# A triangular inverse kept as two diagonal 64x64 blocks until its last merge

## The edit

For chunks of 128 tokens, the working tiles hold only the two diagonal 64x64 blocks: rows 0 to 63 those of block 0 and rows 64 to 127 those of block 1, both in columns 0 to 63 (`W = 64`). Each head's product becomes two of 64x64, from rows 0 to 63 into PSUM partitions 0 to 63 and from rows 64 to 127 into partitions 64 to 127. Transposing block 1 is a product with the identity (two passes). A mask of `bm` becomes one VectorE operation per block; other VectorE and ScalarE operations on these tiles have 192 elements a partition instead of 384. The blocks live in columns 64 to 127 of `pw`, which is called `td`. The last merge computes only the 64x64 block below the diagonal, without a mask, and ScalarE copies the two diagonal blocks into the full `tt_`. The chunk of 32 tokens keeps its single block.

```diff
-GDN_TB = Table(..., ("diag", P), ("diag_t", P), ("off", 3, P), ("seq", NS))
+GDN_TB = Table(..., ("diag", 64), ("diag_t", 64), ("off", 2, 64), ("eye", 64), ("seq", NS))
...
+        def diagonal(R):
+            return (((0, 64), (64, P)), 64) if R == P else (((0, R),), R)
+        inverse_of = lambda R: pw[:, :, 64:P] if R == P else tt_
...
+            def turn(to, t, r0, r1):
+                if r0:
+                    return mm(to, t, ident[r0:r1, r0:r1], start=True, stop=True)
+                return pe.transpose(to, t, ident[r0:r1, r0:r1])
...
-                        pe.transpose(bank(BA_[x])[0:R, y], bm[0:R, h, 0:R], ident[0:R, 0:R])
+                        for r0, r1 in blocks:
+                            turn(bank(BA_[x])[r0:r1, W * (h - h0):W * (h - h0 + 1)], bm[r0:r1, h, r0:r1], r0, r1)
...
+                def in_blocks(x, pair, lhs, rhs):
+                    h0, h1 = HALVES[x]
+                    for h in range(h0, h1):
+                        for r0, r1 in blocks:
+                            last = mm(bank(pair[x])[r0:r1, W * (h - h0):W * (h - h0 + 1)], lhs[r0:r1, h, 0:W],
+                                      rhs[r0:r1, h, 0:W], start=True, stop=True)
+                    return last
...
+                def lower(x, pair, lhs, rhs, rows):
+                    h0, h1 = HALVES[x]
+                    for h in range(h0, h1):
+                        last = mm(bank(pair[x])[0:W, W * (h - h0):W * (h - h0 + 1)], lhs[rows, h, 0:W], rhs[rows, h, 0:W],
+                                  start=True, stop=True)
                     return last
                 for k in range(squares):
                     for x in range(2):
                         pe.wait_ge(inv_dve[x], n[x].dve)
-                        product(x, BA_, sub(pwt), sub(pw), R, R).then_inc(inv_pe[x], 1)
+                        in_blocks(x, BA_, pwt, pw).then_inc(inv_pe[x], 1)
...
-                            turned(x, pw).then_inc(inv_pe[x], 1)
+                            turned(x, pw, blocks).then_inc(inv_pe[x], 1)
...
-                        product(x, BC, sub(pw), sub(tt_), R, R).then_inc(inv_pe[x], 1)
+                        in_blocks(x, BC, pw, td).then_inc(inv_pe[x], 1)
                 for k in range(merges):
...
-                        product(x, BA_, sub(pw), sub(tt_), R, R).then_inc(inv_pe[x], 1)
-                        turned(x, tt_).then_inc(inv_pe[x], 1)
+                        if k < merges - 1:
+                            in_blocks(x, BA_, pw, td).then_inc(inv_pe[x], 1)
+                            turned(x, td, blocks).then_inc(inv_pe[x], 1)
+                        else:
+                            lower(x, BA_, bm, td, slice(W, P)).then_inc(inv_pe[x], 1)
+                            turned(x, td, blocks[0:1]).then_inc(inv_pe[x], 1)
...
-                        product(x, BC, sub(tn), sub(zz), R, R).then_inc(inv_pe[x], 1)
+                        if k < merges - 1:
+                            in_blocks(x, BC, tn, zz).then_inc(inv_pe[x], 1)
+                        else:
+                            lower(x, BC, tn, zz, slice(0, W)).then_inc(inv_pe[x], 1)
+                            n[x].act += 1
...
                 for x in range(2):
                     pe.wait_ge(inv_dve[x], n[x].dve)
+                    pe.wait_ge(inv_act[x], n[x].act)
...
-                        out(x, zz, BA_, R, R).then_inc(inv_act[x], 1)
+                        out(x, zz, BA_, W, R if k < merges - 1 else W).then_inc(inv_act[x], 1)
+                    if k == merges - 1:
+                        for x, (h0, h1) in enumerate(HALVES):
+                            for r0, r1 in blocks:
+                                last = f(tt_[r0:r1, h0:h1, r0:r1], inverse_of(R)[r0:r1, h0:h1, :], ACT.Copy)
+                            last.then_inc(inv_act[x], 1)
...
+            dve.memset(tt_[64:P, :, 0:64], 0.0)
...
+                def masked(x, mask):
+                    h0, h1 = HALVES[x]
+                    for r0, r1 in blocks:
+                        last = tt(pw[r0:r1, h0:h1, 0:W], bm[r0:r1, h0:h1, r0:r1],
+                                  mask[r0:r1, 0:W].unsqueeze(1).to_broadcast([r1 - r0, 3, W]), ALU.mult)
+                    return last
...
+                        if k < merges - 2:
+                            masked(x, GC["off"][:, k + 1, :])
                         if k < merges - 1:
-                            tt(half(pw, x), half(bm, x), heads(GC["off"][:, k + 1, :], 3), ALU.mult)
-                        add(tt_, BC, x).then_inc(inv_dve[x], 1)
+                            add(td, BC, x).then_inc(inv_dve[x], 1)
+                        else:
+                            h0, h1 = HALVES[x]
+                            ts(tt_[0:W, h0:h1, W:P], from_bank(BC, x, W)[0:W], -1.0, None, ALU.mult).then_inc(inv_dve[x], 1)
```

More of the change, by code:

```diff
@@ L73 @@
                  ("head", 36), ("over", NSLC // 2, NSLC), ("drop", NSLC // 2), ("pair", ROWS))
-GDN_TB = Table(("cum", P), ("cum_s", TS), ("all_s", TS), ("mask", P), ("mask_s", TS), ("diag", P), ("diag_t", P),
-               ("off", 3, P), ("seq", NS))
+GDN_TB = Table(("cum", P), ("cum_s", TS), ("all_s", TS), ("mask", P), ("mask_s", TS), ("diag", 64), ("diag_t", 64),
+               ("off", 2, 64), ("eye", 64), ("seq", NS))
 def view(ap, *shape):
@@ L1442, in product @@
                 return last
+            def turn(to, t, r0, r1):
+                if r0:
+                    return mm(to, t, ident[r0:r1, r0:r1], start=True, stop=True)
+                return pe.transpose(to, t, ident[r0:r1, r0:r1])
             for ci, (R, cols, squares, merges) in enumerate(CHUNKS):
+                blocks, W = diagonal(R)
                 kT = lambda h: gproj[:, GK + h, cols]
@@ L1482, in pe_gdn, with turned @@
                     n[x].dve += 1
-                def turned(x, t):
+                td = inverse_of(R)
+                def in_blocks(x, pair, lhs, rhs):
                     h0, h1 = HALVES[x]
                     for h in range(h0, h1):
-                        last = pe.transpose(bank(BB[x])[0:R, R * (h - h0):R * (h - h0 + 1)], t[0:R, h, 0:R], ident[0:R, 0:R])
+                        for r0, r1 in blocks:
+                            last = mm(bank(pair[x])[r0:r1, W * (h - h0):W * (h - h0 + 1)], lhs[r0:r1, h, 0:W],
+                                      rhs[r0:r1, h, 0:W], start=True, stop=True)
+                    return last
+                def turned(x, t, some):
+                    h0, h1 = HALVES[x]
+                    for h in range(h0, h1):
+                        for r0, r1 in some:
+                            last = turn(bank(BB[x])[r0:r1, W * (h - h0):W * (h - h0 + 1)], t[r0:r1, h, 0:W], r0, r1)
+                    return last
[4 more added lines that the diff above has]
+                                  start=True, stop=True)
                     return last
@@ L1609, in act_gdn @@
                         act.wait_ge(inv_pe[x], n[x].pe)
-                        out(x, pw, BA_, R, R).then_inc(inv_act[x], 1)
+                        out(x, pw, BA_, W, R).then_inc(inv_act[x], 1)
                         n[x].pe += 1 if k == squares - 1 else 2
@@ L1693, in dve_gdn @@
             dve.wait_ge(conv_stored, 32)
+            dve.memset(tt_[64:P, :, 0:64], 0.0)
             for ci, (R, cols, squares, merges) in enumerate(CHUNKS):
-                heads = lambda t, k=3: t[0:R, 0:R].unsqueeze(1).to_broadcast([R, k, R])
+                blocks, W = diagonal(R)
+                td = inverse_of(R)
+                heads = lambda t: t[0:R, 0:W].unsqueeze(1).to_broadcast([R, 3, W])
+                own_blocks = lambda t, x: t[0:R, HALVES[x][0]:HALVES[x][1], 0:W]
+                def masked(x, mask):
[3 more added lines that the diff above has]
+                                  mask[r0:r1, 0:W].unsqueeze(1).to_broadcast([r1 - r0, 3, W]), ALU.mult)
+                    return last
                 half = lambda t, x: t[0:R, HALVES[x][0]:HALVES[x][1], 0:R]
@@ L1711, in dve_gdn @@
                     dve.wait_ge(bm_ready, 2 * ci + x + 1)
-                    tt(half(pw, x), half(bm, x), heads(GC["diag"]), ALU.mult)
+                    masked(x, GC["diag"])
                 for x in range(2):
                     dve.wait_ge(tr_done, 2 * ci + x + 1)
-                    own(tt(half(pwt, x), from_bank(BA_, x), heads(GC["diag_t"]), ALU.mult))
-                    tt(half(tt_, x), half(pwt, x), heads(ident), ALU.add).then_inc(inv_dve[x], 1)
+                    own(tt(own_blocks(pwt, x), from_bank(BA_, x, W), heads(GC["diag_t"]), ALU.mult))
+                    tt(own_blocks(td, x), own_blocks(pwt, x), heads(GC["eye"]), ALU.add).then_inc(inv_dve[x], 1)
                     n[x].dve += 1
@@ L1731, in add @@
                 def add(t, pair, x):
-                    return tt(half(t, x), half(t, x), from_bank(pair, x), ALU.add)
+                    return tt(own_blocks(t, x), own_blocks(t, x), from_bank(pair, x, W), ALU.add)
                 for k in range(squares):
@@ L1738, in dve_gdn @@
```

(16 more changed lines are left out.)

## The computation

```python
A = jnp.where(strict, jnp.einsum('nbhid,nbhjd->nbhij', kb, k) * decay, 0.0)
rhs = jnp.concatenate([v * beta[..., None], kb * jnp.exp(gc)[..., None]], axis=-1)
sol = lax.linalg.triangular_solve(A, rhs, left_side=True, lower=True, unit_diagonal=True)
u, w = sol[..., :DV], sol[..., DV:]
...
def step(S, xs):
    v_new = uc - jnp.einsum('bhck,bhkv->bhcv', wc, S)
    o = ... + jnp.einsum('bhij,bhjv->bhiv', qkc, v_new)
    S = S * jnp.exp(gl)[..., None] + jnp.einsum('bhck,bhcv->bhkv', kc * jnp.exp(gl - gcc)[..., None], v_new)
    return S, o
S, o = lax.scan(step, S0.astype(f32), (q, k, u, w, gc, qk))
```

## The kernel as it stood

| | |
|---|---|
| time, median of 3 | 1928.94 us |
| lowest of 3 | 1928.65 us |
| profiled execution, its own time | 1928.75 us |
| span of that execution in the profile | 1927.0 us |
| TensorE matmul busy | 1856.8 us (96%) |
| VectorE busy | 1043.2 us (54%) |
| ScalarE busy | 515.5 us (27%) |
| share of TensorE in the chain that ended last | 88% |
| all products by the helper at L1440, busy | 111.7 us |
| mean granted TensorE clock | 0.979 |

### One profiled run, no edit

One profiled execution on the slowest core, in us unless ns is written; L12 is line 12 of the kernel. 1 busy time (PEld: TensorE's weight loads), 2 busy tenths in 40 slices (PEclk: granted clock), 3 DMA queues, 4 the chain that ended last, 5 costly groups with the idle time before them and its releaser, 6 DMA issues.

```text
span 1927.0 us, 26939 instructions
## 1 busy us (share of the span) xinstructions
PE 1856.8 (96%) x10298; PEld 1505.3 (78%) x10298; DVE 1043.2 (54%) x2354; ACT 515.5 (27%) x1290; POOL 39.1 (2%) x48
## 2 busy tenths in 40 slices
PE   8999999999899999999999999999899999999997
PEld 7778555788688888888877787888768888888886
DVE  5440777766654454454446675565665545445434
ACT  2222777344312122000003523433331222110000
POOL 0000000000010000000010000000001000000001
PEclk9999999999899999999999999999989999999998
DMA  6524000666342222222242122100111222222211
GB/s 254 213 101 135 1 1 1 188 204 201 135 161 79 75 88 88 81 73 88 88 158 102 52 66 76 73 1 1 42 66 66 70 84 88 88 72 82 88 66 47
DMA packets 59904, 175.35 MB, mean 91 GB/s; under 512 B 6529, under 2 KB 39442, under 8 KB 46338
## 3 DMA queue, kind: packets, MB, share of 16 engines
q1 hardware_dynamic: 58050, 162.94, 25.3%
q0 software_dynamic: 1728, 10.70, 1.5%
HBM read 164.88 MB, written 12.93 MB: 92 GB/s over the span
## 4 chain that ended last, share of the span: by engine, by line
PE 88%; ACT 5%; DVE 5%; issue 2%; DMA 0%; POOL 0%; DVEq 0%; SPq 0%; ACTq 0%; POOLq 0%
PE psum L1890 60%; PE psum L1440 5%; PE psum L926 4%; ACT sbuf L816 2%; PE psum L771 1%; PE psum L751 1%; PE psum L1868 1%; PE psum L1967 1%; PE psum L655 1%; PE psum L1486 1%; PE psum L1544 1%; PE psum L1973 1%; PE psum L2041 1%; PE psum L1561 1%; PE psum L733 1%
## 5 line engine op out<-in xcount | busy, mean ns | idle before, releaser
L1890 PE MATMUL psum<-sbuf 128*128 128x272 f32 x5152 | 1199.9, 394 | 4.5 <-ACT sbuf L2182 1.4
L1890 PEld LDWEIGHTS psum<-sbuf 128*128 128x128 f32 x5152 | 975.3, 190 | 217.6 <-issue 12.4
L1440 PE MATMUL psum<-sbuf 128*128 128x128 f32 (+3 forms) x828 | 111.7, 281 | 16.3 <-DVE sbuf L1716 7.5
L2132 ACT ACTIVATE sbuf<-sbuf 128x544 f32<-128x544 f32 x32 | 20.8, 649 | 396.9 <-DVE sbuf L2491 387.5
L1440 PEld LDWEIGHTS psum<-sbuf 128*128 128x128 f32 (+3 forms) x828 | 99.5, 192 | 25.7 <-DVE sbuf L1716 9.5
L2370 DVE TENSOR_TENSOR sbuf<-sbuf 128x512 f32<-128x512 f32 x92 | 63.4, 689 | 72.9 <-PE psum L1890 72.7
L2374 DVE TENSOR_TENSOR sbuf<-sbuf 128x512 f32<-128x512 f32 x92 | 63.8, 693 | 52.0 <-PE psum L1890 50.2
L926 PEld LDWEIGHTS psum<-sbuf 128*128 128x128 f32 x672 | 77.4, 189 | 8.6 <-issue 7.7
L926 PE MATMUL psum<-sbuf 128*128 128x128 f32 x672 | 82.7, 277 | 0.0
L2218 ACT ACTIVATE sbuf<-psum 128x272 f32<-128x272 f32 x32 | 12.7, 398 | 192.0 <-PE psum L1890 192.0
L1603 ACT ACTIVATE sbuf<-psum 128x384 f32<-128x384 f32 (+2 forms) x76 | 36.2, 478 | 103.7 <-PE psum L1440 87.7
(11 more groups left out here) (416 smaller groups left out, 2061.4 us busy)
## 6 DMA issues: line engine op xcount, KB each, us to landing
sbuf<-in_w SPq DMA_DIRECT2D x100, 1024.0 KB, 4.9
sbuf<-in_pages SPq DMA_DIRECT2D x256, 128.0 KB, 2.6
sbuf<-in_mcache SPq DMA_DIRECT2D x2, 4096.0 KB, 16.3
sbuf<-in_win SPq DMA_DIRECT2D x8, 512.0 KB, 4.5
out_win_o<-in_win POOLq DMA_DIRECT2D x8, 512.0 KB, 10.1
sbuf<-in_state SPq DMA_DIRECT2D x6, 512.0 KB, 5.5
out_state_s<-sbuf POOLq DMA_DIRECT2D x6, 512.0 KB, 3.0
sbuf<-in_x SPq DMA_DIRECT2D x1, 2176.0 KB, 13.8
```

The lines of the kernel that those rows point to most:

```text
L1440: last = mm(bank(pair[x])[0:rows, width * (h - h0):width * (h - h0 + 1)], lhs(h), rhs(h), start=True, stop=True)
L1890: ins = mm(to, lhs(k), rhs(k), start=first and k == 0, stop=k == 3, skip_group_check=True)
```

## Expected

In the four full chunks' inverse, TensorE streaming was taken to bound the squares and a dependent chain the merges. Savings of 5.4 us a chunk, 22 us for four, gave 1908 us, between 1893 and 1930.

## Measured

Change in run time: +2.6%.

The changed kernel takes 1974.58 us (median of 4, 1970.07 to 1975.74) against 1928.8 us for the kernel before: ratio 1.0259, 95% interval 1.0238 to 1.028. It is slower, where 1908 us and a gain were forecast. Of the four executions of the kernel before, three took 1920.28 to 1928.94 us and one, a slow run that the ratio leaves out, 2317.57. The profiled execution took 1970.07 us, its span is 1968.3 us.

A forecast was written before the change was run, and what follows sets the result against it.

The forecast's parts named there:

- The sum: Savings in one full chunk's inverse, from squares, merges, last merge and start: 5.4 us a chunk, 22 us for four.
- strongest way to be slower: Recurrence: more gaps on TensorE keep the granted clock at the lower level for half of it, adding about 40 us, 1950 us.
- opposite quarters overlap: Products of three heads: twelve 64-column passes overlap, 0.67 to about 0.41 us; if the quarters don't, 1921 us.
- VectorE's operations of 192 elements: VectorE work in the inverse: about 0.34 us each, between 0.55 for 384 elements and 0.23 for 96.
- the three squares: Squares in a chunk's inverse, where TensorE streams without a gap: about 0.8 us saved in each.
- the two merges: Merges before the last: each saves 0.8 us, from products, copy and add, less 0.13 for the split mask.
- the last merge: End of the inverse: half the products and no second block save 1.3 us, less 0.4 for ScalarE's new copies.
- the start: Start of a full chunk's inverse: 0.5 us saved.

## Looking back

### Why the prediction was wrong

**Main cause.** The changed kernel is slower because its turns go back and forth, head by head, between a transpose of block 0 and a product with the identity for block 1, both in 64 columns of the array. Each change stalls TensorE, and with the quarter products around them the clock stays at its lower level, 1.2 instead of 2.4 GHz, for most of the inverse. With block 0 turned by a product too, and nothing else changed but the order in which `bm` and `qd` are turned (which is worth under 1 us a chunk), the kernel took 1902.68 us against 1974.58: 71.9 us, which turns a loss of 2.6% into a gain of 1.1%.

**The step that failed: the turn had no price.** The sum counted products, copies, adds and masks, and left the transposes at what they were. A head's turn took 0.11 us before and took 0.43 us at the full clock, 0.64 us at the lower, after. The diff said that block 1 is turned by a product, and that it would alternate with transposes could be seen in it; none of the rows read from the profile before gave a price for such a pair. The kernel before, with its 128x128 tiles and only its turns split into a transpose and a product of 64 columns each, lost 57 us at the full clock: 0.59 us for a head. With the same alternation on whole 128x128 tiles a head's three passes took 0.33 us, just their streaming time. So it is not the kind of instruction that stalls, but its change in a part of the array. A change of the part alone stalls as well: a 64x64 transpose started 0.27 us behind a 128x128 one, where 128x128 transposes start 0.11 apart.

The Trainium skill, "TensorEngine Tiling (Array Packing)", Tiling Modes, says that "Changing tiling mode (not just tile) drains the TensorE", and under Restrictions that column tiling excludes the transpose mode with float32 input. By these two each change in a turn would be a drain. The traces agree: stalls with 64 columns, none with 128; and with the turns split, a transpose of 64 columns came without delay behind a product of the whole array (0.77 us after the start of its six passes, as before), but 0.37 us after the start of a product in 64 columns, whose two passes take 0.22. No run here shows the mode itself.

**The clock: named, but from another cause and at too low a price.** The prediction's strongest way to be slower was that more gaps on TensorE hold the lower clock for half of the recurrence, 1950 us. The clock did stay low, at a mean of 0.69 in a chunk of 55 us, but TensorE showed no more gaps: it was busy for 54 us. That figure counts the stalls, so whether they act on the clock as gaps would is not shown. The fall itself was not new. The kernel before and the one with every block turned by a product fell to the lower level in the squares of some chunks too, and were back within 4 us; the changed kernel stood at 0.50 for 36 us of its first chunk. Quarter products alone had a mean of 0.95 to 1.00 in a chunk, alternation among products of full tiles 0.97 to 1.00; the two together 0.65 to 0.69. What in them keeps the clock down stays open.

How much is clock and how much stall can be read from the first merge of a chunk: 3.97 us without alternation, about 5.0 with it at the full clock, 7.22 with it at the lower. About two thirds of what alternation costs a merge come by the clock. For the whole kernel this split is an estimate from one part of it. With the transposes only grouped, three and three, the kernel took 1942.14 us (one run), and its chunks ran from 38 us at a clock of 1.00 to 51 us at 0.67.

**What held.** That opposite quarters overlap: twelve passes take 0.35 us where six full ones took 0.67, better than the 0.41 taken from products in half the array. That VectorE's operations of 192 elements take about 0.34 us: they took 0.36. And the total of the rest of the sum: without the alternation a chunk takes 36.7 us instead of 42.6, 5.9 us saved where 5.4 were forecast, and 1902.7 us lie near the 1908 of the prediction. Its terms fit less well, so that the total comes this near is in part luck: in the first chunk, at the full clock in both kernels, the three squares saved 3.3 us where 2.4 were forecast, the two merges 1.6 where 1.6, the last merge 1.6 where 0.9, and the start nothing where 0.5. In a merge of that kernel TensorE waits: VectorE's operations end the idle time before each first product (0.55 and 0.83 us).

### What to carry to other kernels

When products move into quarters of the array, move every transpose among them to the same form: a product with the identity has two passes for one, and was still cheaper here (0.35 us for three heads, where the mix took about 1.3 at the full clock). For halves of the array the stall was seen, the remedy was not tried. Price each change of form in a stream of small products, from the starts and not from busy shares, since a stalled TensorE counts as busy. And read the granted clock by stage before and after: the loss by the clock was larger here than the stalls that went with it.

### What the hardware showed that was not expected

- A change between a float32 transpose and a product in 64 columns costs about 0.13 us at the full clock, an estimate from the kernel with split turns: 0.59 us for a head of three passes that stream in 0.33, with two changes. With 128 columns it costs nothing that can be seen: a head took 0.33 us.
- Two 64x64 quarters on the diagonal overlap almost wholly: passes of 64 columns start 0.029 us apart on average (twelve in 0.35 us), where half of a 128-column pass of 0.111 would be 0.055.
- A loss of the clock can lie in how long it stays down: it fell in the squares of three kernels, for less than 4 us in two of them and for 36 us where quarter products and transposes alternated.
- More work for the whole array did not dependably keep the clock up: with ten products of 128x128 by 256 added to each chunk it still stood at 0.50 for 18.5 us in the first chunk, and the kernel took 2018.16 us.
